# Expert rows gathered in quarters and transposed on VectorE, expert results scattered to token and pick order

## The chip, the cores and the metric

The program runs on one core of a Trainium2 chip. Its time is the device time of one execution in microseconds, from launch to the last store. The core's engines are named as the profile names them: PE (TensorE, with PEld for its weight loads), DVE (VectorE), ACT (ScalarE), POOL (GpSimd) and SP (SyncE, which here only issues DMAs). Sixteen DMA engines serve two queues: q1, which SP feeds and whose descriptors the hardware writes, and q0, which POOL feeds and whose descriptors software writes.

## The reference

Two layers, each with four token mixers on a residual stream of 512 tokens by 1024 channels in float32, a mixture of experts, a gated per-layer embedding and a layer norm. The change touches the experts. What they compute, cut to the core:

```python
scores = sigmoid(x2d @ router_w)                      # 512 tokens x 64 experts
_, top_idx = top_k(scores + router_bias, 8)
top_w = top_s / top_s.sum(-1) * 2.5
# for each expert e, over the tokens that picked it:
h = silu(xs @ w_gate[e]) * (xs @ w_up[e])             # 1024 -> 256
y = (h @ w_down[e]) * wts                             # 256 -> 1024
routed = segment_sum(y, token)                        # 8 rows are added per token
shared = (silu(x2d @ sh_gate) * (x2d @ sh_up)) @ sh_down
return routed + shared
```

There are 4096 picks per layer (512 tokens, 8 each), and 64 experts of 3 MB of weights each (gate, up and down of 1 MB).

## The kernel before

Each layer is three phases with a barrier between them: `build_mixers`, `build_experts`, `build_finish`. Between the last two, `build_more_rounds` looks at the largest number of tokens that one expert has and runs extra rounds only if it is above 96; in the profiled execution they do not run.

`build_experts` begins with `routing_plan`, a list of steps that sets the order on all engines: x is transposed (`xt`), the router's scores are made and the 8 best experts marked in `sel` (`rt`), the shared expert runs in four token tiles (`sg`, `sh`, `sd`), and among its steps DVE draws, for each expert, the list of its tokens (`lt`, twelve `pk` steps of 8 tokens, `lo`), while `cnt` and `places` work out in which row of the result each token's picks will lie. `lo` gives `token_col`: for each pass and each partition a token number, or 512 for an empty place.

Then come 48 passes. A pass has 128 rows of the 6144 (64 experts with 96 places each) and so holds rows of two experts (`pass_parts`). About 85 of the 128 rows are tokens and the rest are empty. In each pass p:

- POOL gathers the rows of x with one indirect DMA of 4 KB per row into `xg[p % 2]` (empty places are out of bounds and skipped). It waits for `x_full[1]` of pass p-2.
- PE transposes them into two PSUM banks (`flip_x`, line 2158), ACT and DVE copy one bank each into `xgT` (`take_x`).
- PE multiplies by the gate and up weights (`gate_up`), ACT takes the silu (`gate`), DVE multiplies (`hidden`), PE transposes the product (in `body`), ACT copies it, PE multiplies by the down weights, and ACT and DVE copy half of the result each into `y[p % 2]`.
- SP stores the 128 rows of `y` in one DMA of 512 KB, empty rows too, and loads weights: gate and up of expert e+6 when the last pass of expert e has used its slot (`gu_full`), down of expert e+5 after that pass's last product (`y_full`).

PE's order in `body(p)` is: transpose of the hidden rows of p, `gate_up(p+1)`, `flip_x(p+2)`, the down product of p. DVE's order is `hidden(p+1)`, `take_x(p+2)`, then the copy of `y` of pass p. Weights arrive 8 KB per partition and DMA.

`build_finish` adds the embedding's product (PE: `pg`, `pp`), and for each of four token tiles eight rows of results times their weights: for three tiles on DVE (`rows`), for the last one on PE with diagonal matrices (`row_sums`). POOL gathers these rows, 32 indirect DMAs of 128 rows, through 18 buffers.

Of the kernel before, what the change touches and what calls it, by code (L numbers as in the profile page):

```python
# [19 lines left out]
F32 = mybir.dt.float32  # L20
# [35 lines left out]
def shape_constants():  # L56
# [29 lines left out]
        "before": (p[:, None] < p[None, :]).astype(f),  # L86
        "expert_code": np.broadcast_to(np.arange(1, n_exp + 1), (P, n_exp)).astype(f),
        "token_id": (np.arange(4)[None, :] * P + p[:, None]).astype(np.int32),
        "token_rank": np.broadcast_to((seq - tok).astype(f), (n_exp, seq)),
        "no_token": np.full((P, ROUNDS * SLOTS * n_exp // P), seq, np.int32),  # L90
# [199 lines left out]
def build_mixers(nc, ctx, T, layer, W, keep, sem):  # L290
# [11 lines left out]
    centre, half_swap = keep["centre"], keep["half_swap"]  # L302
# [99 lines left out]
    slot_loaded = [sem(f"weights_in_slot{n}") for n in range(WSLOTS)]  # L402
    params_in, alibi_in, s5_in, ln_in = (
# [41 lines left out]
    def _(eng):  # L445
# [40 lines left out]
        eng.dma_start(rope[:, 1, :], T["rope_sin"]).then_inc(rope_in, 16)  # L486
        for step in plan:
# [645 lines left out]
    def _(eng):  # L1133
# [21 lines left out]
        for step in plan:  # L1155
# [20 lines left out]
            elif kind == "krs":  # L1176
# [3 lines left out]
                eng.wait_ge(act_bank_copied, A.nth(("kr",)))  # L1180
                chain(b[:, :], [(half_swap[:, :], kr)]).then_inc(dve_bank_full, 1)
# [340 lines left out]
def routing_plan():  # L1522
# [4 lines left out]
    steps += pk[6:8] + [("cnt", 0), ("sg", 2)] + pk[8:9] + [("sd", 1, 0), ("sd", 1, 1), ("sh", 2)] + pk[9:12]  # L1527
    steps += [("sg", 3), ("lo",), ("cnt", 1), ("cnt", 2), ("sd", 2, 0), ("sd", 2, 1), ("cnt", 3), ("tot",), ("sh", 3), ("sd", 3, 0)]
    return steps + [("first_x",), ("sd", 3, 1), ("places",)]

def build_token_table(nc, ctx, T, keep, sem):

    token_id = ctx.enter_context(nc.sbuf_tensor("token_id", [P, 4], I32))
    cleared, ids_in, listed = sem("token_table_cleared"), sem("token_ids_in"), sem("tokens_listed")
    block = ctx.enter_context(nc.Block())

    @block.gpsimd
    def _(eng):
        eng.dma_start(T["token_table"].rearrange("(p n) o -> p (n o)", p=P), T["no_token"]).then_inc(cleared, 16)
        eng.dma_start(token_id[:, :], T["token_id"]).then_inc(ids_in, 16)  # L1540
        eng.wait_ge(cleared, 16)
# [8 lines left out]
def build_more_rounds(nc, T, layer, W, keep):  # L1550
# [4 lines left out]
    with nc.If(most > SLOTS):  # L1555
        phase(nc, build_token_table, T, keep)
        with nc.Fori(1, ROUNDS) as r:
            with nc.If(most > r * SLOTS):
                phase(nc, build_late_round, T, layer, W, keep, r)
                phase(nc, build_combination, T, keep)  # L1560
# [1051 lines left out]
```

## Time and profile before

| | |
|---|---|
| median of 3 runs | 3088.24 us (3081.64 to 3093.36) |
| the profiled execution's own time | 3083.72 us |
| its span in the profile | 3082.2 us |
| granted TensorE clock, mean | 0.981 of 2.4 GHz |
| PE busy | 2941.1 us, 95% of the span |
| routing, shared expert (first layer) | about 786 to 852 us |
| the 48 passes (first layer) | about 852 to 1433 us |
| finish (first layer) | about 1444 to 1540 us |

The two layers run the same code and have the same shape in the profile, the second one 1539 us later. PE's busy share says little by itself here, because PE can be busy while the DMA engines are busy too; the slices below it show both by time. "DMA share" is the mean over the 16 DMA engines of the time that their packets took, and it can read slightly above 1, since a packet's time includes some overlap with its neighbour's.

### The profile page before, as it was taken

The page shows a single profiled execution, that of the slowest core. Times are in us where ns is not written, and L with a number is a line of the kernel's source. Part 1 is how long each engine was busy: PE and PEld are TensorE (multiplying, and loading weights), DVE is VectorE, ACT ScalarE, POOL GpSimd, SP SyncE. Part 2 cuts the span into 40 slices and gives each one's busy share as a digit, 9 for nine tenths or more (in the row PEclk, how much of TensorE's full clock was granted, in tenths as well). Part 3 has the DMA queues.
Part 4 walks back from the last instruction along what each step waited for, and adds up shares of the span by engine and source line. Part 5 has one row for each costly group of instructions (what it writes and reads, how often), then busy time and mean ns, then how long its engine had stood idle before and what let it go on. Part 6 is the DMA issues. An engine that isn't in the chain of part 4 may idle for free. (4 is left out here: it accounts for less than half of the span.)

```text
span 3082.2 us, 38285 instructions
## 1 busy us (share of the span) xinstructions
PE 2941.1 (95%) x15256; PEld 1356.1 (44%) x15256; DVE 887.8 (29%) x1606; ACT 568.7 (18%) x1200; POOL 415.0 (13%) x572
## 2 busy tenths in 40 slices
PE   8999999899799999998989999998998999999988
PEld 3546544447433333333345465454474333333333
DVE  1112375213521111111711123762135211111117
ACT  2231232110111111111121312321101111111111
POOL 1000067000010000002210000670000100000022
PEclk9999999999999999999999999999999999999999
DMA  7121152330779999997461211523307799999974
GB/s 157 55 68 56 41 106 62 55 115 22 310 299 417 417 418 416 418 419 274 183 129 55 68 55 49 98 62 55 122 15 316 305 418 417 417 417 418 418 273 176
DMA packets 225350, 662.14 MB, mean 215 GB/s; under 512 B 46432, under 2 KB 126976, under 8 KB 175744
## 3 DMA queue, kind: packets, MB, share of 16 engines
q1 hardware_dynamic: 199104, 583.84, 50.5%
q0 software_dynamic: 26048, 75.63, 7.7%
q8 instruction: 128, 2.10, 0.3%
q14 instruction: 70, 0.57, 0.1%
HBM read 614.37 MB, written 61.80 MB: 219 GB/s over the span
## 5 line engine op out<-in xcount | busy, mean ns | idle before, releaser
L1139 PE MATMUL act_bank<-xT,wring 128*128 128x512 f32 (+1 forms) x1728 | 768.1, 598 | 3.9 <-DMA wring<-in_w_in_dram 1.8
L2182 PE MATMUL expert_gu_bank<-expert_w_gu,expert_rows_T 128*32 128x512 f32 (+1 forms) x5120 | 679.5, 594 | 0.0
L1139 PEld LDWEIGHTS act_bank<-xT,wring 128*128 128x128 f32 (+1 forms) x1728 | 321.3, 189 | 409.9 <-issue 407.1
L2182 PEld LDWEIGHTS expert_gu_bank<-expert_w_gu,expert_rows_T 128*32 128x32 f32 (+1 forms) x5120 | 197.6, 115 | 408.5 <-issue 397.1
L2213 PE MATMUL expert_y_bank<-expert_w_dn,expert_hidden 128*32 128x512 f32 (+1 forms) x2560 | 349.9, 596 | 0.9 <-ACT expert_hidden L1996 0.9
L1953 POOL DMA_INDIRECT expert_xg<-x_scratch,expert_token_col x96 | 97.4, 1015 | 1109.9 <-PE expert_x_bank L2156 979.2
L2017 DVE TENSOR_TENSOR expert_hidden<-expert_hidden,expert_gu_bank 128x256 f32<-128x256 f32 x96 | 40.4, 421 | 676.8 <-ACT expert_hidden L1966 676.8
L2213 PEld LDWEIGHTS expert_y_bank<-expert_w_dn,expert_hidden 128*32 128x32 f32 (+1 forms) x2560 | 93.9, 115 | 183.8 <-issue 171.4
L982 DVE SCALAR_TENSOR_TENSOR thm<-thm,dve_bank 128x512 f32<-128x512 f32 x64 | 44.1, 688 | 395.6 <-PE dve_bank L1139 395.1
L1966 ACT ACTIVATE expert_hidden<-expert_gu_bank 128x256 f32<-128x256 f32 x96 | 36.8, 383 | 643.2 <-PE expert_gu_bank L2182 643.2
L2143 DVE COPY expert_rows_out<-expert_y_bank 128x512 f32<-128x512 f32 x96 | 66.4, 692 | 269.2 <-PE expert_y_bank L2213 269.0
L2459 PE MATMUL finish_act_bank<-expert_w_gu,x1T 128*128 128x512 f32 x256 | 117.1, 612 | 21.7 <-PEq L1568 21.7
L2156 PEld LDWEIGHTS expert_x_bank<-ident,expert_xg 128*128 128x128 f32 x768 | 93.1, 194 | 80.5 <-issue 77.9
L1139 PE MATMUL act_bank<-wring,mixT 128*128 128x256 f32 x512 | 111.0, 379 | 3.2 <-issue 3.2
L2156 PE MATMUL expert_x_bank<-ident,expert_xg 128*128 128x128 f32 x768 | 111.3, 288 | 0.9 <-DMA expert_xg<-x_scratch,expert_token_col 0.9
L777 ACT ACTIVATE thm<-act_bank 128x512 f32<-128x512 f32 x64 | 38.1, 595 | 397.0 <-PE act_bank L1139 396.6
L1139 PEld LDWEIGHTS act_bank<-wring,mixT 128*128 128x128 f32 x512 | 97.1, 190 | 17.9 <-issue 4.8
L521 POOL DMA_DIRECT2D work<-const_alibi_dram x2 | 1.1, 575 | 727.3 <-DVE cgT L973 727.3
L2459 PEld LDWEIGHTS finish_act_bank<-expert_w_gu,x1T 128*128 128x128 f32 x256 | 50.4, 198 | 86.8 <-issue 85.9
L2004 ACT COPY expert_rows_out<-expert_y_bank 128x512 f32<-128x512 f32 x96 | 56.2, 585 | 168.9 <-PE expert_y_bank L2213 163.8
L1139 PE MATMUL act_bank<-work 128*128 128x128 f32 (+7 forms) x288 | 69.6, 363 | 5.6 <-DVE work L882 1.8
L2013 DVE COPY expert_rows_T<-expert_x_bank 128x512 f32<-128x512 f32 x96 | 66.4, 692 | 23.5 <-PE expert_x_bank L2156 23.5
(371 smaller groups left out, 2805.6 us busy)
## 6 DMA issues: line engine op xcount, KB each, us to landing
expert_w_gu<-in_exp_w_gate_dram SPq DMA_DIRECT2D x128, 1024.0 KB, 15.4
expert_w_gu<-in_exp_w_up_dram SPq DMA_DIRECT2D x128, 1024.0 KB, 19.5
expert_w_dn<-in_exp_w_down_dram SPq DMA_DIRECT2D x128, 1024.0 KB, 14.8
wring<-in_w_in_dram SPq DMA_DIRECT2D x50, 1024.0 KB, 5.4
y_scratch<-expert_rows_out SPq DMA_DIRECT2D x96, 512.0 KB, 15.1
wring<-in_w_branch_dram SPq DMA_DIRECT2D x12, 1024.0 KB, 5.0
wring<-in_w_out_dram SPq DMA_DIRECT2D x8, 1024.0 KB, 5.1
expert_w_gu<-in_ple_gate_w_dram SPq DMA_DIRECT2D x4, 2048.0 KB, 21.5
```

Of the source, the lines that this page charges most:

```text
L777: act(eng.activation(thm[:, m % 2, :], b[:, :], ACT.Tanh, scale=0.5).then_inc(act_bank_copied, 1), act_bank_copied)
L982: dve(stt(thm[:, m % 2, :], thm[:, m % 2, :], 1.0, b[:, :], ALU.add, ALU.mult).then_inc(dve_bank_copied, 1), dve_bank_copied)
L1139: ins = mm(out, lhs, rhs, start=n == 0, stop=n == len(pairs) - 1)
L1953: pool.indirect_dma_start(xg[:, p % 2, :], None, T["x1_dram"], bass.IndirectOffsetOnAxis(token_col[:, c:c + 1], 0), bounds_check=511, oob_ ...
L2004: act.copy(y[:, p % 2, 0:512], by[0][:, :]).then_inc(y_copied[0], 1)
L2013: eng.tensor_copy(xgT[:, p % 2, 4:8, :].rearrange("p a b -> p (a b)"), bx[1][:, :]).then_inc(x_copied[1], 1)
L2017: eng.tensor_tensor(h[:, p % 2, :], silu[:, p % 2, :], bg[p % 2][:, 256:512], ALU.mult).then_inc(h_ready, 1)
L2143: eng.tensor_copy(y[:, p % 2, 512:1024], by[1][:, :]).then_inc(y_copied[1], 1)
L2156: return pe.transpose(out, src, ident[:, :])
L2182: ins = mm(bg[b][c:c + n, :].rearrange("p (a n) -> p a n", a=2), xgT[:, b, k, c:c + n], w_gu[:, e % R, :, k, :], start=k == 0, stop=k == 7)
L2213: ins = mm(by[n][c:c + m, :], hT[:, k, c:c + m], w_dn[:, e % D, k, 512 * n:512 * n + 512], start=k == 0, stop=k == 1)
L2459: ins = mm(out, lhs, rhs, start=n == 0, stop=n == len(pairs) - 1)
```

## The change

**Gather and transpose.** x in DRAM is looked at as 2048 quarter rows of 1 KB. POOL issues four indirect DMAs per pass. DMA b brings the rows of places 32b to 32b+31 in such a way that quarter q of each row lies on partitions 32q to 32q+31. Four DVE transposes of 32 by 32 blocks (`turn_x`) then give `xgT` directly in SBUF. `flip_x` on PE, both `take_x` copies and their two PSUM banks are gone; the banks join the rings of the routing steps.

**Results.** A row's number is now its token times 8 plus its pick. POOL scatters the rows of each pass by that number with one indirect DMA, and empty rows are out of bounds and left out. The finish phase reads its rows with plain DMAs that SP issues. `cnt` and `places` are gone; the number is made with three small DVE operations per token tile in `rt`, one more drawing step in `pk`, and a spread copy. The path for more than 96 tokens of an expert is simplified; it does not run here.

**Tables.** `centre` and `half_swap` are loaded in each layer's mixer phase instead of once at the start.

```diff
+        quarters = T["x1_dram"].rearrange("t (q n) -> (t q) n", q=4)
+        def gather(p):
+            if p >= 2:
+                pool.wait_ge(x_turned, p - 1)
+            for b in range(4):
+                pool.indirect_dma_start(xg[:, p % 2, b, :], None, quarters, bass.IndirectOffsetOnAxis(piece[:, 4 * p + b:4 * p + b + 1], 0),
+                                        bounds_check=2047, oob_is_err=False).then_inc(x_in[p % 2], 16)
+        for p in range(4):
+            gather(p)
+        pool.wait_ge(picks_ready, 5)
         for p in range(PASSES):
-            if p >= 2:
-                pool.wait_ge(x_full[1], p - 1)
-            c = p % 3 * (PASSES // 3) + p // 3
-            pool.indirect_dma_start(xg[:, p % 2, :], None, T["x1_dram"], ...)
+            if p + 4 < PASSES:
+                gather(p + 4)
+            for n in range(2):
+                pool.wait_ge(y_copied[n], p + 1)
+            pool.indirect_dma_start(T["y_dram"], bass.IndirectOffsetOnAxis(row_pick[:, p:p + 1], 0), y[:, p % 2, :], None,
+                                    bounds_check=4095, oob_is_err=False).then_inc(y_stored[p % 2], 16)
...
-            for n in range(2):
-                sp.wait_ge(y_copied[n], p + 1)
-            load(y_rows[p * P:(p + 1) * P], y[:, p % 2, :], y_stored[p % 2])
...
+        def turn_x(p):
+            eng.wait_ge(x_in[p % 2], 64 * (p // 2 + 1))
+            if p >= 2:
+                eng.wait_ge(gu_full, p - 1)
+            for b in range(4):
+                ins = eng.transpose(xgT[:, p % 2, :, 32 * b:32 * b + 32], xg[:, p % 2, b, :].rearrange("p (m k) -> p k m", k=8))
+            ins.then_inc(x_turned, 1)
...
-            if p + 2 < PASSES:
-                flip_x(p + 2)
...
             elif kind == "lo":
+                dve(ts(picks.rearrange("p (e g) -> p g e", g=3), by_group, -1.0, 4096.0, ALU.mult, ALU.add).then_inc(dve_bank_copied, 1), dve_bank_copied)
+                dve(ts(piece[:, :], picks, 3, 2, ALU.logical_shift_right, ALU.logical_shift_left).then_inc(dve_done, 1), dve_done)
+                dve(tt(piece[:, :], piece[:, :], quarter[:, :].to_broadcast((P, 4 * PASSES)), ALU.bitwise_or).then_inc(picks_ready, 1), picks_ready)
+                for g in range(4):
+                    dve(eng.tensor_copy(row_pick[32 * g:32 * g + 32, :], picks[32 * g:32 * g + 32, g::4]).then_inc(picks_ready, 1), picks_ready)
...
+        picked = T["y_dram"].rearrange("(i p k) d -> i k p d", i=4, k=TOP_K)
+                load(rows[n % NB], picked[i, k], row_in[n % NB])
-                pool.indirect_dma_start(rows[n % NB], None, y_rows,
-                                        bass.IndirectOffsetOnAxis(keep["pick_row"][:, i, k:k + 1], 0)).then_inc(row_in[n % NB], 16)
```

How the instructions stand, first on PE from the last routing steps to the first passes. `expert_gu_bank<-expert_w_gu,expert_rows_T` is `gate_up`, `expert_x_bank` is `flip_x`, `expert_h_bank` the transpose of hidden rows, `expert_rows_out,expert_rows_T` the shared expert's `sd`, and the forms with `ones` are `cnt` and `tot`. Before:

```order
L2152 MATMUL expert_gu_bank<-expert_hidden 128x64
L2152 MATMUL expert_y_bank<-expert_hidden,ones 128x64 x4
L2156 MATMUL expert_h_bank<-ident,expert_rows_T 128x128 x2
L2152 MATMUL expert_gu_bank<-expert_rows_out,expert_rows_T 128x512 x2
L2156 MATMUL expert_x_bank<-ident,expert_xg 128x128 x8
L2152 MATMUL expert_gu_bank<-expert_rows_out,expert_rows_T 128x512 x2
L2182 MATMUL expert_gu_bank<-expert_w_gu,expert_rows_T 32x512 x32
L2156 MATMUL expert_x_bank<-ident,expert_xg 128x128 x8
L2156 MATMUL expert_h_bank<-ident,expert_hidden 128x128 x2
L2182 MATMUL expert_gu_bank<-expert_w_gu,expert_rows_T 64x512 x16
L2156 MATMUL expert_x_bank<-ident,expert_xg 128x128 x8
L2213 MATMUL expert_y_bank<-expert_w_dn,expert_hidden 32x512 x16
```

And after the change, the same place:

```order
L2142 MATMUL route_bank<-expert_hidden,ones 128x64 x4
L2146 MATMUL expert_h_bank<-ident,expert_rows_T 128x128 x2
L2142 MATMUL expert_gu_bank<-expert_rows_out,expert_rows_T 128x512 x4
L2159 MATMUL expert_gu_bank<-expert_w_gu,expert_rows_T 32x512 x32
L2146 MATMUL expert_h_bank<-ident,expert_hidden 128x128 x2
L2159 MATMUL expert_gu_bank<-expert_w_gu,expert_rows_T 64x512 x16
L2188 MATMUL expert_y_bank<-expert_w_dn,expert_hidden 32x512 x16
```

The eight transposes of each pass have left PE, and nothing has come in their place; a pass is now the hidden transpose, `gate_up` and the down product.

On DVE, in the steady passes, `expert_hidden<-expert_hidden,expert_gu_bank` is `hidden`, then comes the x step, and `expert_rows_out<-expert_y_bank` is the copy of `y`. Before:

```order
L2017 TENSOR_TENSOR expert_hidden<-expert_hidden,expert_gu_bank 128x256
L2013 COPY expert_rows_T<-expert_x_bank 128x512
L2143 COPY expert_rows_out<-expert_y_bank 128x512
L2017 TENSOR_TENSOR expert_hidden<-expert_hidden,expert_gu_bank 128x256
L2013 COPY expert_rows_T<-expert_x_bank 128x512
```

After:

```order
L2026 TENSOR_TENSOR expert_hidden<-expert_hidden,expert_gu_bank 128x256
L2021 STREAM_TRANSPOSE expert_rows_T<-expert_xg 128x8x32 x4
L2133 COPY expert_rows_out<-expert_y_bank 128x512
L2026 TENSOR_TENSOR expert_hidden<-expert_hidden,expert_gu_bank 128x256
L2021 STREAM_TRANSPOSE expert_rows_T<-expert_xg 128x8x32 x4
```

One copy from PSUM has become four transposes from SBUF, at the same place in the order, between `hidden` and the copy of `y`.

On POOL, the passes after the change (before it, this was one row, 48 gathers of 128x1024 one after the other):

```order
L1953 DMA expert_xg<-x_scratch,expert_piece 128x256 x20
L1964 DMA y_scratch<-expert_rows_out,expert_row_pick 4096x1024
L1953 DMA expert_xg<-x_scratch,expert_piece 128x256 x4
L1964 DMA y_scratch<-expert_rows_out,expert_row_pick 4096x1024
L1953 DMA expert_xg<-x_scratch,expert_piece 128x256 x4
```

POOL issues five indirect DMAs per pass instead of one, and the store of results has moved from SP's queue to behind the gathers in POOL's.

## Rows read from the trace of the kernel before

**Rows 1.** The profile's page: DMA share in 40 slices of 77 us, in tenths.

```profile
DMA  7121152330779999997461211523307799999974
```

**Rows 2.** Busy time by stretch: PE, PEld, DVE, ACT, POOL, clock, DMA share, GB/s.

```profile
786.00:852.00 66.00, 60.06 (x259) 35.12 (x257) 38.40 (x107) 13.02 (x20) 4.20 (x5) 0.98 0.93 368
852.00:1433.50 581.50, 580.25 (x4313) 206.38 (x4312) 96.76 (x168) 91.87 (x191) 45.66 (x46) 1.00 0.97 394
...
860.00:880.00 20.00, 20.00 (x145) 7.27 (x144) 6.54 (x10) 2.90 (x7) 2.42 (x2) 1.00 0.65 225
```

**Rows 3.** Timeline of one steady pass: start, duration (us), instruction, idle before.

```profile
920.62 0.50 PE L2156 MATMUL expert_h_bank<-ident,expert_hidden 128*128 128x128 f32 x2
...
921.05 7.07 PE L2182 MATMUL expert_gu_bank<-expert_w_gu,expert_rows_T 128*32 128x512 f32 x64
...
928.06 1.16 PE L2156 MATMUL expert_x_bank<-ident,expert_xg 128*128 128x128 f32 x8
...
928.61 0.42 DVE L2017 TENSOR_TENSOR expert_hidden<-expert_hidden,expert_gu_bank 128x256 f32<-128x256 f32 x1 [7.18 <-ACT expert_hidden L1966]
...
929.15 3.64 PE L2213 MATMUL expert_y_bank<-expert_w_dn,expert_hidden 128*32 128x512 f32 x32
929.25 0.69 DVE L2013 COPY expert_rows_T<-expert_x_bank 128x512 f32<-128x512 f32 x1 [0.22 <-PE expert_x_bank L2156]
929.99 0.99 POOL L1953 DMA_INDIRECT expert_xg<-x_scratch,expert_token_col  x1 [11.12 <-PE expert_x_bank L2156]
...
932.72 0.51 PE L2156 MATMUL expert_h_bank<-ident,expert_hidden 128*128 128x128 f32 x2
```

**Rows 4.** DMA queues in 940 to 1360 us: packets, MB, share.

```profile
q1 hardware_dynamic: 24825, 162.49, 93.6%
q0 software_dynamic: 4995, 12.37, 7.5%
q8 instruction: 25, 0.41, 0.4%
```

**Rows 5.** Up weights, issue to landing: 920 to 1000, then 1280 to 1360.

```profile
DMA to landing us min/median/max: 14.9/18.1/20.5
...
DMA to landing us min/median/max: 19.3/23.3/26.7
```

**Rows 6.** DMA queues in 1502 to 1540 us, where out rows of 4 KB are stored.

```profile
q1 hardware_dynamic: 432, 1.57, 10.2%
```

**Rows 7.** DMA queues in 640 to 720 us, where packets are of 1 KB.

```profile
q1 hardware_dynamic: 4388, 4.46, 16.7%
```

**Rows 8.** Gathers of expert rows, issue to landing: at 851, then 940 to 1360.

```profile
DMA to landing us min/median/max: 3.7/3.7/3.7
...
DMA to landing us min/median/max: 7.8/8.5/10.0
```

**Rows 9.** Timeline: first gather, first transposes on PE, first pass.

```profile
841.05 1.08 POOL L1953 DMA_INDIRECT expert_xg<-x_scratch,expert_token_col  x1 [53.74 <-DVE expert_code L2079]
...
849.21 1.16 PE L2156 MATMUL expert_x_bank<-ident,expert_xg 128*128 128x128 f32 x8 [0.51 <-DMA expert_xg<-x_scratch,expert_token_col]
...
852.02 7.07 PE L2182 MATMUL expert_gu_bank<-expert_w_gu,expert_rows_T 128*32 128x512 f32 x64
```

**Rows 10.** Timeline: issue of the last down weights, and the last down product.

```profile
1406.33 3.83 SPq L1892 DMA_DIRECT2D expert_w_dn<-in_exp_w_down_dram  x1
...
1429.07 3.64 PE L2213 MATMUL expert_y_bank<-expert_w_dn,expert_hidden 128*32 128x512 f32 x32 [0.46 <-ACT expert_hidden L1996]
```

**Rows 11.** The last down weights' way, issue to landing.

```profile
DMA to landing us min/median/max: 17.1/17.1/17.1
```

**Rows 12.** DMA issues in 1433 to 1447 us: the last result store.

```profile
y_scratch<-expert_rows_out SPq DMA_DIRECT2D x1, 512.0 KB, 2.6
```

**Rows 13.** Groups in the finish: embedding products, and a pass of DVE over 1024.

```profile
L2459 PE MATMUL finish_dve_bank<-expert_w_gu 128*128 128x512 f32 x32 | 15.8, 617 | 2.1 <-DMA expert_w_gu<-in_ple_w_dram 2.1
...
L1515 DVE TENSOR_SCALAR x_now<-x_now,finish_mv,finish_rstd 128x1024 f32<-128x1024 f32 x4 | 3.2, 811 | 0.1
```

More of the change, by code:

```diff
@@ L1679, in body @@
                 gather(e + 2, j % 2)
+            store(e, i, j)
         expert_loop(pool, body)
@@ L1805, in pass_parts @@
     return [(e + 2, 0, 32), (e + 3, 32, 32), (e + 3, 64, 32), (e + 3, 96, 32)]
-def list_parts(first):
-    taken = [96 * m - P * first for m in range(4)]
-    return [(m, c, n, c - taken[m]) for m, c, n in pass_parts(first)]
+QUARTER = 256
 def last_pass(e):
@@ L1873, in build_experts @@
     x_in = [sem(f"x_in{n}") for n in range(2)]
[L1874 removed]
+    x_turned, spread_ready = sem("xT_ready"), sem("lists_spread")
     gu_full, silu_done, h_ready, h_full, h_copied = (
@@ L2134, in _ @@
             if p + 2 < PASSES:
-                take_x(p + 2)
+                turn_x(p + 2)
             if p < 2:
@@ L2247, in _ @@
             elif kind == "lt":
-                pe.wait_ge(chosen, 4)
+                pe.wait_ge(valued, 4)
                 for i in range(4):
-                    ins = flip(V.bank(step)[0:n_exp, toks(i)], sel[:, i, :])
+                    ins = flip(V.bank(step)[0:n_exp, toks(i)], left[:, i, :])
                 ins.then_inc(dve_bank_full, 1)
             elif kind == "lo":
-                pe.wait_ge(listed, PICKS)
-                for first in range(3):
-                    for m, c, n, place0 in list_parts(first):
-                        ins = mm(V.bank(step)[c:c + n, first * (PASSES // 3):(first + 1) * (PASSES // 3)], lists[:, place0:place0 + n],
-                                 ident[0:n_exp, m:n_exp:4], start=True, stop=True)
@@ L2258, in _ @@
-                ins.then_inc(dve_bank_full, 1)
-            elif kind == "cnt":
-                i = a[0]
-                pe.wait_ge(chosen, i + 1)
-                pe.wait_ge(tables_in, 32)
-                chain(V.bank(step)[:, 0:64], [(ones[:, :], sel[:, j, :]) for j in range(i)] + [(before, sel[:, i, :])]).then_inc(dve_bank_full, 1)
+                pe.wait_ge(spread_ready, 1)
+                for g in range(3):
+                    ins = mm(V.bank(step)[:, g * n_exp:(g + 1) * n_exp], spread[:, toks(g)], ident[0:n_exp, 0:n_exp], start=True, stop=True)
@@ L2367, in _ @@
         load(ln_b[:, :], W["ln2_b"][layer].partition_broadcast(P), ln_in)
+        picked = T["y_dram"].rearrange("(i p k) d -> i k p d", i=4, k=TOP_K)
+        for i in range(4):
+            for k in range(TOP_K):
+                n = i * TOP_K + k
+                if n >= NB:
+                    eng.wait_ge(added, n - NB + 1)
+                load(rows[n % NB], picked[i, k], row_in[n % NB])
         for i in range(4):
```

285 lines of the change are left out of this document (99 added, 186 removed).

## The prediction, made before the changed kernel ran

> **What bounds the kernel now.** I read the page first: DMA share by slices [rows 1], beside PE's 95%. The slices show two stretches of some 600 us, one per layer, in which the DMA engines are at 0.9 or more; everywhere else they are mostly idle. These stretches are the expert passes. The busy times by stretch say the same in numbers [rows 2]: from 852 to 1433.5 us PE is busy 580 of 581.5 us and the DMA share is 0.97. So one question decides this change: PE and the DMA engines are both full, and what happens if one of them is relieved?
>
> The timeline of a pass [rows 3] gives PE's side. From one transpose of hidden rows to the next are 932.72 - 920.62 = 12.10 us, and the starts leave no gap: 0.43 hidden transpose, 7.01 gate and up, 1.09 x transposes (`flip_x`), 3.57 down. PE waits for nobody. ACT, DVE and POOL wait for PE.
>
> The queue totals [rows 4] give the DMA side. In 420 us (34.7 passes) the shares add up to 101.5%, that is 12.28 us of packet time per pass of 12.10 us. The queue is full. It is even a little over: from the window around 960 us to the one around 1320 us the median time from issue to landing of the up weights grows from 18.1 to 23.3 us [rows 5], 5.2 us in 29.7 passes, 0.17 us per pass. PE does not feel it, because a slot is refilled several passes before its use. So the passes are PE bound by a hair, with the DMA engines right behind.
>
> **Part 1, PE loses `flip_x`.** 1.09 us per pass. A pass could take 11.01 us; over 47 of them 51 us per layer.
>
> **Part 2, the DMA work of a pass.** Prices of one packet on one engine, from three rows. A row of 4 KB: 10.2% of 38 us times 16 engines is 62 us for 1.57 MB, 384 rows, so 0.161 us [rows 6]. A packet of 1 KB: 16.7% of 80 us times 16 is 214 us for 4388 packets, 0.049 us [rows 7]. A left-out place or a semaphore write: q0 has 12.37 MB in the pass window, 3020 rows, and 4995 packets; 7.5% of 420 us times 16 is 504 us, less 3020 times 0.161 leaves 18 us for 1975 packets, 0.009 us [rows 4]. So left-out rows do cost nearly nothing, and the change can do what it says. Taking the rows out of q1 (128 times 0.161 per pass) leaves 0.314 us for a packet of 8 KB of weights.
> - Removed: q0's 0.91 us per pass and the stores' 128 x 0.161 / 16 = 1.29 us; together 2.20.
> - Added, per pass: 85.3 rows x 4 quarters x 0.049, 85.3 scattered rows x 0.161, and 294 small packets (five DMAs with 43 places and 16 semaphore writes each) x 0.009; together 32.9 us over 16 engines, 2.06 us.
> - Net: -0.14 us. The smaller stores save 0.43, the quarters and their small packets give most of it back.
>
> 12.28 - 0.14 = 12.14 of packet time, which at the share of 1.015 that the full queue shows is 11.96 us. By the growing landing times, which tell of the engine that ends last, the need was 12.10 + 0.17, and becomes 12.13. I take the middle: 12.05 us per pass, DMA bound, where PE would need 11.01. So nearly all of part 1 becomes PE's waiting. Passes: -0.05 x 47 = -2 us per layer, bounds -7 and +1.
>
> **Part 3, how much lead can be spent.** The last down weights were issued at 1406.33 and landed 17.1 us later [rows 10, 11], at 1423.4; their product starts at 1429.07. So at the end of the layer there are 5.7 us of lead that a faster PE can use. I take 2 of them (the second rival says why not all).
>
> **Part 4, DVE.** The copy of 0.69 us becomes four transposes of 128x256 from SBUF. No transpose on DVE is in the trace. Nearest rows: 128x1024 from SBUF in 0.81 us [rows 13], 512 columns from PSUM in 0.69 us, so 1.4 for 1024 [rows 3]; upper bound twice that, 2.8 us, if the strided reading costs double. I take 1.4: four instructions with one input each, as the PSUM copy, and two of those make 1024 columns. Cover: `hidden` ends at 929.03; without `flip_x` the down product starts at 928.06, and `gate_up` of the next pass 3.57 + 0.43 us later, at 932.06. So the transposes have 3.0 us before PE would notice, and both bounds fit; price if they do not: the excess per pass. Behind them on DVE is the copy of `y`, which waits for the down product anyway (931.6).
>
> The Trainium skill ("VectorE: DVE Perf Modes", The three transpose paths) gives 311 ns for a 128x128 bf16 transpose on DVE and says that it works on 32x32 blocks only. Eight of these would be an estimated 2.5 us, and the part would still cost nothing.
>
> **Part 5, POOL and its queue.** POOL issues five DMAs per pass at 0.99 us [rows 3], some 5 to 7 us of 12. Free. The gathers of pass p+4 start when `turn_x(p+2)` is done and are wanted two passes, 24 us, later; the scatter behind them has about 20 us until the copy of pass p+2 wants its buffer. The queue is the question. A gather lands in 3.7 us beside an idle queue and in 8.5 beside a full one [rows 8]. It is 144 packets (4995 in 34.7 passes [rows 4]), nine per engine; if each gives way to one 8 KB packet of weights, that is 9 x 0.314 = 2.8 us, and the other 2 us are weights already handed to the engine. I read it as turn by turn.
>
> **Part 6, start and end of the stage.** First x: gather issued at 841.05, there at 849.21, first pass at 852.02 [rows 9]. Now four must be issued, the fourth some 4 us later, and it lands 3.7 to 8.2 us after that: 849 to 853, and 1.4 us of transposes. PE needs no `cnt` steps and has its shared work done sooner. Bounds 0 and +4, I take +1. The added drawing step and copy on DVE (some 2 us beside the removed `cnt` steps) end before PE has done the last shared gate and up product, and `half_swap`, loaded in the mixers, is wanted long after the first weights: 0 for both; if that cover were gone, 1 to 2 us per layer. End: the last store took 2.6 us [rows 12]; a scatter costs the gather's 3.7 to 8.5: +1 to +6, I take +2, since weights are no longer under way.
>
> **Part 7, finish.** PE bound (two products fill it). POOL's gathers no longer compete with the load of `ple_w`, for which PE waited 2.1 us [rows 13]: -2, bounds -2 and 0. Row loads come as plain DMAs in SP's order; they are needed late.
>
> **Sum per layer:** passes -2, lead -2, start +1, last scatter +2, finish -2, makes -3; small savings of the shorter first phase make -1 for the program. Twice -3 and -1 is -7: 3083.7 becomes 3077. The shown median is 3088.2, 0.15% above that execution; on its scale **3081 us**. A difference under 0.5% (15 us) can hardly be told from none here, and this one is.
>
> **Rivals.**
> - *Fast: the DMA work falls at once and the lead is spent.* Then a pass is 11.96 (-7), all 5.7 us of lead go, and the engines' idle time when the first slots come free (share 0.65 in 860 to 880, 7 us [rows 2]) shrinks by 3, as PE frees slots faster. -16, and +1 for the rest: twice -15, -30, 3056 us. For it: landing times leave much slack for x. Against: the turns. The Trainium skill ("DMA: Bandwidth & Descriptors", Queues, rings and completion order; SWDGE vs HWDGE vs iDMA) says that an engine changes queues only after a whole packet, of up to 4096 B preferably and often 9 to 17 descriptors. By that rule four quarters pass in one turn, and this case is the one.
> - *Slow: POOL's queue loses its turns.* It now has 45 packets per engine and pass (32 quarters, 8 rows, 5 semaphore writes) instead of 9. Turn by turn beside weights that is 45 x 0.314 + 2.06 = 16.2 us per pass, more than any pass. The weights need only 32 packets per pass, so they run ahead until their slots are full, and then x catches up. As long as some queue has work the engines lose nothing, and 12.05 stands. The point where it turns: x late by more than DVE's 3.0 us of cover stops `y`'s copy, PE, and with PE the release of slots, and then the engines idle. If they idle 0.3 to 0.5 us per pass, a pass is 12.4 to 12.5: +14 to +21 per layer, some +36 in all, 3120 us. This decides the sign.
> - *PE bound.* If the engines can deliver 4.89 MB (4.19 of weights, 0.35 in, 0.35 out) in 11.01 us, 444 GB/s, the whole 51 us per layer are gained: 2985 us. The full queue moves 175 MB in 420 us, 416 GB/s [rows 4]. Hardly.
>
> The same page (Specifications) puts the fabric's ceiling at 435 GB/s, which would shut this case out as well.
>
> **Chances.** Forecast 0.42 (3065 to 3100), fast 0.28, slow 0.25, PE bound 0.03, something else 0.02. Leaving out the extremes, the range is 3046 to 3122 us. Faster by over 0.5%: fast, PE bound and the forecast's edge, 0.36. Slower: slow and the rest, 0.26. Within: 0.38.
>
> **What would show it.** Right: a mean pass of 12.0 to 12.1 us with PE gaps of about 1 us per pass, and a DMA share at or above 1.0 with about 404 GB/s (4.89 MB in 12.1). Parts: DVE transposes of 1.4 us in all, gathers landing in 12 to 16 us instead of 8.5, first pass near 853 us of its layer, no wait for `ple_w`. PE's gaps ended by weights speak for the fast case, gaps ended by DVE's transposes that wait for x for the slow one; a DMA share under 0.97 in mid-stage is the mark of the latter. I am wrong if packets of 1 KB cost more than 0.049 us when they alternate with 8 KB ones: each further 0.01 us is 0.2 us per pass, 20 us for the program.

## The result, and the profile after

The kernel before takes 3087.9 us (median of 14 runs), the changed kernel 3100.0 us (14 runs): a ratio of 1.0037, 95% interval 1.0026 to 1.0048. The forecast was 3081, a gain of 7 us; the change costs 11.4 us by this ratio. The profiled execution of the changed kernel spans 3099.3 us at a clock of 0.970.

I divided both traces at the same instructions. Times in us, first and second layer:

| part | before | after | difference |
|---|---|---|---|
| mixers (first x transposes to the first of the routing) | 773.6 / 775.7 | 783.0 / 786.5 | +9.4 / +10.8 |
| routing, to the first gate and up product | 66.6 / 66.3 | 67.0 / 68.2 | +0.4 / +1.9 |
| passes, to the end of the last down product | 580.7 / 580.7 | 576.9 / 574.0 | -3.8 / -6.7 |
| to the first product of the finish | 11.1 / 10.6 | 14.4 / 15.3 | +3.4 / +4.7 |
| finish, to the end of the row sums | 89.7 / 87.5 | 87.6 / 87.2 | -2.0 / -0.3 |

Everything from the routing on adds up to -2.4 us. The loss lies in the mixers, for which the forecast had 0.

Each column is one execution, and the traces of the experiments below show how far its rows can be trusted. With the old experts and finish (the kernel before and experiments 2 and 11), the passes take 580.7 us in all six layers and the way to the finish 10.4 to 11.3 us. With those of the changed kernel it is 572.9 to 576.9 us and 14.0 to 15.8. These two differences are clear. The routing takes 66.3 to 68.4 us with the old code and 65.7 to 68.9 with the new, the finish 86.6 to 89.7 and 86.4 to 87.9, so the differences of these two rows can't be told from none.

First the passes, by stretches of the changed kernel (columns as in [rows 2]):

```profile
861.50:1438.50 577.00, 537.65 (x3936) 175.55 (x3936) 162.51 (x296) 64.47 (x144) 235.51 (x232) 0.98 0.96 383
860.00:880.00 20.00, 15.75 (x98) 5.34 (x98) 4.55 (x9) 0.76 (x2) 10.00 (x10) 0.91 0.40 144
```

PE is busy 537.7 of 577.0 us, where [rows 2] had 580.3 of 581.5. Its work fell by 43 us and the stage by 4 to 7. The DMA queues between 940 and 1360 us, and what PE waited for in the passes:

```profile
DMA packets 31902, 171.87 MB, mean 409 GB/s; under 512 B 7802, under 2 KB 7854, under 8 KB 14031
q1 hardware_dynamic: 20069, 146.15, 85.3%
q0 software_dynamic: 11802, 25.27, 15.7%
...
expert_w_gu<-in_exp_w_up_dram SPq DMA_DIRECT2D x47, 1024.0 KB, 31.8
```

```profile
PE expert_gu_bank L2159 <- issue: 32.8, 20, 2.8
PE expert_gu_bank L2159 <- DVE expert_rows_T L2021: 4.5, 2, 2.8
PE expert_y_bank L2188 <- DMA expert_w_dn<-in_exp_w_down_dram: 3.7, 1, 3.7
```

The shares add up to 101.0% beside 101.1% for q1 and q0 in [rows 4]: as full as before. The first line also tells how the quarters travel. Only 52 packets lie between 512 B and 2 KB, and 6177 between 2 and 8 KB: quarters of 1 KB do not go one by one, most go four to a packet of 4 KB. Up weights now take 31.8 us to land, where [rows 5] had 18.1 to 23.3. Twenty gaps of up to 2.8 us are booked under "issue"; the experiments below say whose they are.

Then the mixers. SyncE's queue in the first layer and PE around its first `half_swap` product, in the changed kernel:

```profile
14.42 37.10 SPq L461 DMA_DIRECT2D wring<-in_w_in_dram  x8
...
52.60 1.09 SPq L484 DMA_DIRECT2D rope<-const_rope_cos_dram  x1
...
54.21 0.44 SPq L486 DMA_DIRECT2D half_swap<-const_half_swap_dram  x1
54.70 0.47 SPq L487 DMA_DIRECT2D centre<-const_centre_dram  x1
...
60.21 2.05 PE L1140 MATMUL dve_bank<-work,half_swap 128*128 128x512 f32 x2 [5.25 <-DMA centre<-const_centre_dram]
```

The eight weight loads ahead of the tables occupy SyncE for 37.1 us, until 51.5. It is not their bytes that take so long. They are 256 KB each, 2 MB in all, and for 16 of these microseconds the DMA engines move next to nothing. In 26 to 42 us (queues as in [rows 4], then the one weight load issued before and still under way, with its size and its time to landing):

```profile
q0 software_dynamic: 104, 0.02, 96.3%
q1 hardware_dynamic: 310, 0.08, 13.9%
...
wring<-in_w_in_dram SPq DMA_DIRECT2D x1, 256.0 KB, 28.8
```

The engines' time goes to 104 packets of GpSimd's queue, 2.4 us each. They belong to small loads of 4 to 8 KB whose elements of 4 bytes lie apart in DRAM (`s_a_re`, `s_a_im`, `s_log_dt`); the last of them, issued by 24.4, lands at 46.9. Meanwhile SyncE stands at a single one of its eight issues for 21.8 us. The kernel before has the same stretch. No run here takes these small loads away, so that they are what holds SyncE is read from the trace and not shown by an experiment.

So two tables of 64 KB that are the last of the first loads are issued at 54.2 and 54.7 and land 5.5 us later, while PE wants them at 55. It stands idle for 5.25 us. In the kernel before, the same product follows its forerunner at once, and the row that could have warned me is there too:

```profile
14.35 37.59 SPq L462 DMA_DIRECT2D wring<-in_w_in_dram  x8
...
53.36 1.05 SPq L485 DMA_DIRECT2D rope<-const_rope_cos_dram  x1
...
55.73 1.10 PE L1139 MATMUL dve_bank<-work,half_swap 128*128 128x512 f32 x2
```

The idle time has a sequel. Two products take 2.05 us instead of 1.10. By stretch, after and then before (the column ahead of the DMA share is the granted clock):

```profile
50.00:60.00 10.00, 4.96 (x12) 1.90 (x10) 7.63 (x5) 1.27 (x2) 0.00 (x0) 0.94 1.14 296
60.00:70.00 10.00, 9.79 (x17) 4.33 (x18) 1.98 (x3) 0.00 (x0) 0.00 (x0) 0.72 0.58 183
```

```profile
50.00:60.00 10.00, 10.00 (x24) 4.29 (x23) 7.71 (x4) 1.27 (x2) 0.00 (x0) 1.00 1.04 288
60.00:70.00 10.00, 10.00 (x25) 4.41 (x24) 2.76 (x5) 2.35 (x4) 0.00 (x0) 1.00 0.56 181
```

PE had stood still for 5.25 us, and then the granted clock is at the lower of its two levels, 1.2 GHz, for 6.8 us (58.8 to 65.6); in the second layer, after 5.15 us without work, for 3.4 us. The Trainium skill ("TensorE: Matmul & The Clock Gate", HAM oscillation) says that a wait for a DMA between two pieces of matmul work can make the engine throttle again and start the next piece cold; this trace agrees, with 2.05 us for two products that had taken 1.10. Comparing the start of each matmul of the two traces, the changed kernel's lag grows by 8.0 us from 50 to 75 us, and by 6.9 in the second layer.

### The profile page after: what moved, and what is told of

Same layout as the page of the kernel before. It is cut to its first block and busy times, and to the rows that moved or that the text cites. A ratio compares the mean times of both kernels' runs of the same rounds, so it can differ in the third digit from the quotient of the medians.

```text
span 3099.3 us, 37441 instructions
## 1 busy us (share of the span) xinstructions
PE 2858.1 (92%) x14420; PEld 1288.1 (42%) x14420; DVE 1035.5 (33%) x1874; ACT 512.8 (17%) x1104; POOL 736.8 (24%) x892
## 5 line engine op out<-in xcount | busy, mean ns | idle before, releaser
L2159 PE MATMUL expert_gu_bank<-expert_w_gu,expert_rows_T 128*32 128x512 f32 (+1 forms) x5120 | 694.8, 606 | 71.1 <-issue 62.1
L1953 POOL DMA_INDIRECT expert_xg<-x_scratch,expert_piece x384 | 389.3, 1014 | 699.9 <-DVE expert_rows_T L2021 496.5
L2159 PEld LDWEIGHTS expert_gu_bank<-expert_w_gu,expert_rows_T 128*32 128x32 f32 (+1 forms) x5120 | 217.4, 117 | 478.0 <-issue 471.5
L2021 DVE STREAM_TRANSPOSE expert_rows_T<-expert_xg 128x256 f32<-128x256 f32 x384 | 214.6, 617 | 2.5 <-DMA expert_xg<-x_scratch,expert_piece 2.5
L2188 PEld LDWEIGHTS expert_y_bank<-expert_w_dn,expert_hidden 128*32 128x32 f32 (+1 forms) x2560 | 102.3, 116 | 246.2 <-issue 246.2
L1964 POOL DMA_INDIRECT y_scratch<-expert_rows_out,expert_row_pick x96 | 98.0, 1020 | 100.3 <-DVE expert_rows_out L2133 73.5
L1140 PEld LDWEIGHTS act_bank<-wring,mixT 128*128 128x128 f32 x512 | 97.1, 190 | 17.9 <-issue 4.8
## 6 DMA issues: line engine op xcount, KB each, us to landing
expert_w_dn<-y_scratch SPq DMA_DIRECT2D x40, 512.0 KB, 12.3
```

What stands on the lines that cost most here:

```text
L1140: ins = mm(out, lhs, rhs, start=n == 0, stop=n == len(pairs) - 1)
L1953: pool.indirect_dma_start(xg[:, p % 2, b, :], None, quarters, bass.IndirectOffsetOnAxis(piece[:, 4 * p + b:4 * p + b + 1], 0), bounds_chec ...
L1964: pool.indirect_dma_start(T["y_dram"], bass.IndirectOffsetOnAxis(row_pick[:, p:p + 1], 0), y[:, p % 2, :], None, bounds_check=4095, oob_is ...
L2021: ins = eng.transpose(xgT[:, p % 2, :, 32 * b:32 * b + 32], xg[:, p % 2, b, :].rearrange("p (m k) -> p k m", k=8))
L2159: ins = mm(bg[b][c:c + n, :].rearrange("p (a n) -> p a n", a=2), xgT[:, b, k, c:c + n], w_gu[:, e % R, :, k, :], start=k == 0, stop=k == 7)
L2188: ins = mm(by[n][c:c + m, :], hT[:, k, c:c + m], w_dn[:, e % D, k, 512 * n:512 * n + 512], start=k == 0, stop=k == 1)
```

## Experiments

**1. The tables early.** The changed kernel, with the two loads at the head of GpSimd's list:

```
-        eng.dma_start(half_swap[:, :], T["half_swap"]).then_inc(mats_in, 16)
-        eng.dma_start(centre[:, :], T["centre"]).then_inc(mats_in, 16)
+        load(half_swap[:, :], T["half_swap"], mats_in)
+        load(centre[:, :], T["centre"], mats_in)
```

> The changed kernel with one thing altered: half_swap and centre are loaded at the head of GpSimd's list of small loads in the mixers, not behind the first weights on SyncE's queue. Theory 1 (the two tables come late: 5.3 us of waiting per layer, then a stretch at the granted clock of 0.5, then DVE and GpSimd meeting at another place): the mixers fall from 783.0 and 786.5 us to those of the kernel before, 773.6 and 775.7, within 1.5 us each; the whole time is 3078 to 3086 us on the scale where before is 3088 and after 3100, a ratio to before of 0.997 to 0.9995. Theory 2 (the mixers are longer for another reason, the tables as buffers of the phase or the routing of loads): they stay above 780 us and the ratio stays above 1.002. Theory 3 (only the wait of 5.3 us goes, the later losses are not its consequence): about 3089, ratio 1.000.

Measured: ratio to before 0.9986 (0.9974 to 0.9999), 0.0051 or 15.8 us below the changed kernel. The total lies in the range of theory 1, and the upper end of its interval just under theory 3's 1.000. In the trace the load is issued early and the wait is gone:

```profile
12.15 0.73 POOL L520 DMA_DIRECT2D half_swap<-const_half_swap_dram  x1 [11.56 <-POOLq L2438]
12.87 0.60 POOL L520 DMA_DIRECT2D centre<-const_centre_dram  x1
...
55.39 1.10 PE L1140 MATMUL dve_bank<-work,half_swap 128*128 128x512 f32 x2
```

My number for the mixers missed: 780.2 and 778.7 us, not 773.6 and 775.7 within 1.5. The next runs say why.

**2. The late tables alone**, in the kernel before: the same two lines behind the rope tables on SyncE, `pe.wait_ge(mats_in, 32)` ahead of the product, nothing else.

> The kernel before with the table part of the change alone: half_swap and centre are buffers of the mixers and are loaded in every layer behind the first weights and the rope tables on SyncE's queue. Experts and finish as before. Theory 1 (late tables cost the wait, the half clock and the shifted meeting of DVE and GpSimd): mixers of 782 to 787 us, whole time plus 14 to 22 us, ratio 1.0045 to 1.007. Theory 3 (the wait alone is theirs): plus 10 to 11 us, ratio 1.0035. Theory 2 (they are not the cause): ratio below 1.002.

Measured: 1.0058 (1.0040 to 1.0076), plus 17.9 us. Mixers of 788.8 and 783.5 us. PE waits 6.1 us, the clock in 60 to 70 us is 0.68, and the lag grows by 8.6 and 7.9 us between 50 and 75. So the table part, by itself, costs what the changed kernel lost, seen from both sides: 15.8 and 17.9 us, of which the wait and the low clock directly are 14.9 to 16.5.

```profile
55.02 0.52 SPq L488 DMA_DIRECT2D half_swap<-const_half_swap_dram  x1
55.58 0.55 SPq L489 DMA_DIRECT2D centre<-const_centre_dram  x1
...
61.54 2.04 PE L1142 MATMUL dve_bank<-work,half_swap 128*128 128x512 f32 x2 [6.13 <-DMA centre<-const_centre_dram]
```

**3. The wait filled with work.** Tables late as in the changed kernel:

```
+                for _ in range(6):
+                    chain(b[:, :], [(ident[:, :], kr)])
                 eng.wait_ge(mats_in, 32)
```

> The changed kernel, tables as late as there, but TensorE computes six products of ident and kr (128x512, some 5 us in all) into the bank of the half_swap product while it waits; they are overwritten. This takes the idle time away and leaves the lateness. Theory 1, part clock (the granted clock fell to 0.5 because TensorE stood idle for 5 us): the clock stays at 1.0 between 55 and 66 us of the layer, the shift there is 5 us and no longer 7 to 8, and the whole is 3 to 6 us faster than the changed kernel, ratio to before 1.0018 to 1.0027. Rival (the clock falls there anyway, or the filling costs what it saves): no difference from the changed kernel, ratio 1.0033 to 1.0041.

Measured: 1.0029 (1.0014 to 1.0043), between the ranges of the theory and of the rival; its interval overlaps that of the changed kernel, so the time alone doesn't decide. The trace does, in the first layer:

```profile
50.00:60.00 10.00, 10.00 (x24) 4.29 (x23) 7.61 (x4) 1.27 (x2) 0.00 (x0) 1.00 1.14 285
60.00:70.00 10.00, 9.92 (x24) 4.17 (x23) 3.23 (x5) 0.30 (x1) 0.00 (x0) 1.00 0.65 207
```

The clock stays at 1.00, and the lag grows by 5.5 us instead of 8.0. In the second layer the tables came later still, PE stood idle for another 1.96 us after the filling, and the clock of that stretch is 0.83, 3.4 us at the lower level: lag +9.1. So the low clock follows the idle time and not the lateness, and in the first layer it is 2.5 us of the 8.

**What fell: the later steps.** My first reading had a third part. Some 3 us more are lost between 440 and 485 us of the changed kernel, where PE waits for VectorE's softmax (here at 454.49, 0.45 us), while small operations of VectorE run beside GpSimd's; I took this for a consequence of the late tables. Over the two layers of fourteen traces (the two kernels and all twelve runs) the lag grows there by 2.8 to 3.4 us in 20 of 28, with early tables and late ones, and it does not in 8, among them both layers of the filled wait and of the profiled execution of before. The tables-early run has it in both layers, the run with half of the down weights (below), whose mixers are the same code, in one: 773.9 and 776.7 us. So this belongs to the execution and not to the change: the profile of before happened to be free of it in both layers, and 5 us of the +20.2 in the table above are that.

**4. Is the pass bound by the DMA engines?** Tables early, and less to load:

```
+            if e >= D:
+                dst, src = dst[:, 0:1, :], src[:, 0:1, :]
```

> Tables early as in the first run, and from the fifth expert on only half of each down weight is loaded (the other half of the slot keeps what an earlier expert left, so the results are those of wrong weights): 0.67 MB less per pass of 4.89 MB, 1.6 us at 410 GB/s. Tables early alone has 12.25 us per pass. DMA bound, as forecast: a pass falls to TensorE's own 11.0 to 11.2 us, the passes of a layer from 576 to about 525 us, the whole to some 2985 us. Rival (GpSimd's queue or DVE's transposes, 2.5 us per pass, set the pass): the passes stay above 565 us and the whole above 3060.

Only the first layer can be read (with wrong rows the routing of the second fills late rounds, hence the whole of 4271 us). Its passes take 531.9 us, 574.3 with tables early:

```profile
852.00:1384.00 532.00, 528.80 (x3936) 163.41 (x3936) 162.47 (x297) 64.36 (x144) 234.19 (x231) 1.00 0.93 358
```

PE is busy 528.8 of 532.0 us with GpSimd and VectorE doing all they did, and of the 32.8 us of gaps that the changed kernel had under "issue" none is left. The bytes were the limit; the expected 525 was 7 too low.

**5. PE given its work back**: eight transposes of `ident` in each pass, where `flip_x` stood.

> Tables early, and TensorE computes eight transposes of ident (128x128, 1.09 us in all) in each pass, where flip_x stood before; their result is used by nobody. DMA bound, as forecast: TensorE's gaps take up nearly all of it; a pass becomes 12.10 to 12.3 us, the passes of a layer 579 to 584 us, the whole 10 to 20 us above tables early, ratio 1.002 to 1.005. This tells how much of the 51 us per layer that flip_x gave free was really had: 5 to 10. Rival (TensorE is on the path in most passes): plus 25 us or more per layer.

Measured: 1.0026 (1.0013 to 1.0039), passes of 580.9 us in both layers, PE busy 577.7 of them. So 51 us per layer less work for PE were worth 6.5 us, 12.3 in the program, as expected.

**6. Half of VectorE's transposes** (`for b in range(4 if p < 2 else 2)`), first layer:

> Tables early, and from the third pass on VectorE transposes only two of the four 128x256 parts (the other half of x transposed stays what it was, so the experts compute on wrong rows; only the first layer is to be read). VectorE's 2.5 us per pass becomes 1.2. DMA bound: the passes of the first layer stay at 573 to 576 us. Rival (the transposes, 2.5 us and not the 1.4 of the forecast, reach over their cover and cost part of TensorE's gaps): they fall by 10 us or more.

Passes of 573.4 us beside 574.3. The transposes are hidden at the 2.5 us that they take.

**7. What a transpose costs.** `"p (k m) -> p k m"` as the source in place of `"p (m k) -> p k m"`:

> Tables early, and VectorE's transposes read each quarter row in plain order and not with a step of eight elements (the channels of x then stand in another order than those of the weights, so the results are wrong; only the first layer is to be read). If the stride costs: 617 ns of a 128x256 transpose fall towards the 200 ns per 256 columns of the plain copies. If the block transposition itself costs: 617 ns stay. In either case the passes stay at 573 to 576 us.

The row of the changed kernel's page and that of this run:

```profile
L2021 DVE STREAM_TRANSPOSE expert_rows_T<-expert_xg 128x256 f32<-128x256 f32 x384 | 214.6, 617 | 2.5 <-DMA expert_xg<-x_scratch,expert_piece 2.5
```

```profile
L2021 DVE STREAM_TRANSPOSE expert_rows_T<-expert_xg 128x256 f32<-128x256 f32 x143 | 50.7, 411 | 0.0
```

Neither expectation in full: 617 ns become 411. A third of the price is the step of eight elements. Passes of 573.1 us.

**8. The scatter alone**: rows of 4 KB gathered, `flip_x` and its copies restored, results scattered (tables early).

> Tables early; results scattered in token and pick order as in the changed kernel, but x gathered in rows of 4 KB and transposed by TensorE with copies by ScalarE and VectorE, as before the change: the scatter alone. Theory (the DMA engines set the changed kernel's pass, TensorE the one before): TensorE needs 12.10 us per pass again, the packets only some 11.9, so the passes of a layer take 579 to 582 us (574 with the quarters), TensorE shows no gaps, the DMA share is 0.97 to 1.0. One gather in place of four: first pass 1 to 3 us sooner. Whole: 3 to 11 us above tables early, ratio to before 0.9995 to 1.002. Rival (the scatters themselves stop TensorE, by VectorE's and ScalarE's waits for a free result buffer): gaps of over 0.2 us per pass and passes over 585 us.

Measured: 1.0079 (1.0058 to 1.0099), 29 us above tables early; 11 was the most I had allowed. The passes came out as expected, 580.8 us in both layers with PE never waiting:

```profile
859.80:1440.60 580.80, 580.32 (x4312) 207.11 (x4312) 93.38 (x154) 92.02 (x191) 93.65 (x92) 1.00 0.94 380
```

What I missed stands behind the last scatter:

```profile
1442.19 0.97 POOL L1964 DMA_INDIRECT y_scratch<-expert_rows_out,expert_row_pick  x1 [3.58 <-DVE expert_rows_out L2140]
...
1460.34 1.19 PE L2404 MATMUL finish_act_bank<-expert_w_gu,x1T 128*128 128x512 f32 x1 [19.74 <-PEq L1549]
```

PE waits 19.7 us, tables early 14.6. In the traces the two programs are 23.6 us apart: 12.8 us in the passes, 10.3 us here. Between the landing at 1444.9 and the barrier the trace has one record of GpSimd, the drain of its queue at the end of a phase, of 7.90 us. With the quarters the same record is 2.43 us. Before the change it was 10.1 us and cost nothing, as GpSimd had issued its last gather long before (it ran from 1389.9). This cost of the change stands in no line of the diff: the engine that issues the last store has its drain on the path. What sets its length stays open: 2.0 to 2.4 us after 240 DMAs of the stage, 7.9 after 96, 10.1 after 48, but 12.4 after the 192 gathers of the next experiment. The first pass was not sooner either (68.0 and 69.3 us after the routing's start, 67.2 and 68.3 with quarters, no more apart than executions of one program): PE has the x transposes to do again.

**9. The quarters alone**: results stored in blocks of 128 rows by SyncE (tables early), first layer.

> Tables early; x in quarters and transposed by VectorE as in the changed kernel, but the results of a pass are stored as one block of 128 rows by SyncE, empty rows too, and not in token and pick order (so the finish adds up wrong rows; only the first layer is to be read): the quarters alone, without the scatter. DMA bound: a pass has 0.4 us more packets (128 x 0.161 / 16 = 1.29 for 0.86 of rows and some 0.03 of small packets), the passes of the first layer grow from 574 to 590 to 595 us. Rival (scatter and store cost the same): 573 to 577. At the end no scatter is waited for: first product of the finish 2 to 4 us sooner after the last down product than the 14.6 us of tables early.

Passes of 590.4 us, and the finish begins 11.2 us after the last down product. Both expected: the scatter in place of the stores is worth 16 us per layer where DMA is the limit, and 3.4 us of them go back at the end. The packets of the empty rows alone had been reckoned at some 19 us. But the run alters a second thing, the queue of the stores, and in 940 to 1360 us VectorE waits 186 us for a result buffer, which it never does there in the kernel before:

```profile
L2132 DVE COPY expert_rows_out<-expert_y_bank 128x512 f32<-128x512 f32 x35 | 24.2, 692 | 188.0 <-DMA y_scratch<-expert_rows_out 186.0 <-PE expert_y_bank L2187 2.0
```

In this stage PE waits 12.5 us ahead of down products, in seven waits. So how much of the 16 us is the empty rows, and how much the stores' place behind the weights on SyncE, is not separated.

**10. `ple_gate` last.** In tables early the two loads hold SyncE from 1390.5 to 1410.6, ahead of the last down weights. They moved behind:

```
                     load_dn(e + D)
+                if e + D == n_exp - 1:
+                    for half in range(2):
+                        load(keep["ple_gate"][half], ple_gate[:, :, 512 * half:512 * half + 512], ple_in)
```

> Tables early, and the two loads of ple_gate (4 MB, some 10 us of all DMA engines, wanted only in the finish) are issued after the last down weights, not ahead of them. In tables early they hold SyncE's queue from 1390.5 to 1410.6, the last down weights are issued at 1410.62 and TensorE waits 3.27 us for them in the last pass; the pass before has 1.0 us of a gap, the one before that 2.0. Theory 4 (the missing lead at the end of the stage is this blocked queue): TensorE waits for no down weights at the end, passes 3 to 6 us shorter per layer (568.5 to 571.5), ratio to before 0.9950 to 0.9968. Rival (the DMA engines are full to the end anyway, so that order does not matter; or ple_gate then comes too late for the finish): passes of 573 to 575, ratio as tables early, 0.9986.

Measured: 0.9969 (0.9955 to 0.9984), passes of 571.4 and 569.9 us (574.3 and 574.5 before this edit). The two ratios' intervals overlap; the passes do not, as the six layers that have them as in the changed kernel take 572.9 us or more. The lines of the changed kernel, then of this run:

```profile
1392.30 19.39 SPq L1896 DMA_DIRECT2D expert_w_gu<-in_ple_gate_w_dram  x2
...
1411.79 4.79 SPq L1896 DMA_DIRECT2D expert_w_dn<-in_exp_w_down_dram  x1
...
1431.99 6.48 PE L2188 MATMUL expert_y_bank<-expert_w_dn,expert_hidden 128*32 128x512 f32 x32 [3.72 <-DMA expert_w_dn<-in_exp_w_down_dram]
```

```profile
1386.95 13.55 SPq L1896 DMA_DIRECT2D expert_w_dn<-in_exp_w_down_dram  x2
...
1400.69 9.40 SPq L1896 DMA_DIRECT2D expert_w_gu<-in_ple_gate_w_dram  x2
...
1423.96 3.64 PE L2188 MATMUL expert_y_bank<-expert_w_dn,expert_hidden 128*32 128x512 f32 x32 [0.46 <-ACT expert_hidden L2002]
```

**11. The same edit in the kernel before.**

> The kernel before, with ple_gate loaded after the last down weights, as in the earlier run on the changed kernel. There TensorE sets the pass and its last down weights come 5.7 us ahead of their product: nothing to gain, passes of 580.7 us as before, ratio 0.999 to 1.001. So the blocked queue at the end would be a cost that only the change has made visible. Rival (ple_gate first costs TensorE time in either kernel, or ple_gate last delays the stores and the finish): passes shorter by over 2 us, or the finish later by over 2 us, ratio outside 0.998 to 1.002.

Measured: 1.0002 (0.9985 to 1.0019), passes of 580.7 us. A queue blocked at the end cost nothing while PE set the pace; the change has made it count.

**12. All together**, with a semaphore for each quarter of the first pass:

> Tables early, ple_gate last, and for the first pass each of the four quarter gathers has its own semaphore, so that VectorE transposes a quarter as soon as it is there. In tables early the four transposes began at 856.78 when the last quarter was there, and TensorE waited 2.84 us for them at 859.11. Theory: three of the four transposes (1.85 us) go beside the later gathers: first pass 1.5 to 1.9 us sooner per layer, ratio 0.001 below ple_gate last. Rival (the quarters land together, whatever the order of issue): no gain, the same as ple_gate last.

Measured: 0.9957 (0.9944 to 0.9970), 3074.5 us: faster than both kernels. But 0.0012 below experiment 10 is within both intervals, and the trace speaks for the rival: the four transposes still begin together, at 857.49, because an addition into `x_now`, which waits for PE until 856.77, stands ahead of them on VectorE. So the new semaphores are not shown to gain anything. The 0.0080 below the changed kernel are the tables and `ple_gate`; the 0.0043 below the kernel before are what the change itself gives once its tables are early (0.0014), and `ple_gate`.

## Why the prediction was wrong

- **The tables** ("wanted long after the first weights: 0 ...; if that cover were gone, 1 to 2 us per layer") is the step that failed, in sign of the result and in size. They are wanted 0.7 us after their issue, and cost 8.0 and 6.9 us per layer in the trace, 15.8 us in the program by experiment 1. I had read when the queue's head is wanted and not how long it holds what stands behind. And the bound was the transfer alone; the clock that follows an idle PE was not in it.
- **Part 1** (PE could take 11.01 us) holds: 531.9 us for 48 passes, 11.08 each, when bytes are taken away.
- **Part 2** (12.05 us per pass, DMA bound, -2 per layer): that the DMA engines bound the pass holds (shares as full, 409 GB/s, experiments 4, 5, 6). With part 3 it made -4; measured -3.8 and -6.7. The price of its main new term was wrong in kind. It had 341 quarter packets of 0.049 us per pass; they went four to a packet, and all of q0 took 1.88 us per pass (15.7% of 420 us over 35 passes) instead of 2.06. On the other side the 512 weight packets of a pass took 0.320 us each where before they had 0.315, 0.15 us more. That the net of -0.14 came out about right is luck.
- **Part 3** (2 of 5.7 us of lead) can't be told apart from part 2 by the stage's length. At the end of the stage the lead was overdrawn: PE waits 3.7 us for the last down weights, behind `ple_gate`. I had taken the 17.1 us to landing of [rows 11] for the changed kernel too. There `ple_gate` holds SyncE for 19.4 us instead of 12.0, and the last weights, issued at 1411.8, let PE go on at 1432.0, 20.2 us later.
- **Part 4** (four transposes 1.4 us) is too low: 2.47 us, inside the bounds of 0.81 and 2.8. The estimate of 2.5 us from the Trainium skill's 311 ns ("VectorE: DVE Perf Modes", The three transpose paths) agrees with this trace in the sum, but by chance: the figure is for bf16, and with a plain source the four transposes take 1.64 us (experiment 7). The cover held (experiment 6).
- **Part 5** (GpSimd and its queue are free): it issues for 235.5 of 577 us, and x stopped PE only at the first passes (4.5 us in two waits). The slow rival's 45 packets per engine and pass were 21 (11802 in 35 passes), as the quarters share packets. The scatters land in 8.7 us, as the gathers in [rows 8]; the forecast of 12 to 16 us for the gathers could not be read, since the profile lists no landing for them.
- **Part 6**: start +1, measured +0.4 and +1.9, within what executions differ by. The course of events is as described: the fourth quarter is issued at 856.4, PE waits 2.8 us. The last scatter +2, measured +3.4 and +4.7, inside the bounds of +1 and +6; the part that I didn't know is GpSimd's drain of 2.4 us.
- **Part 7** (-2): measured -2.0 and -0.3, and not shown to be the change's. The wait for `ple_w` is in neither layer of experiments 2 and 11 either, which keep the old finish (86.6 to 87.7 us); it belonged to the profiled execution of before. The forecast had taken one execution's wait for the kernel's.
- Of the rivals, PE bound is excluded by the passes of 574 us and more. The fast one had -16 per layer, and the parts that it names came to -4 and -7, although four quarters do pass in one packet, as it had argued. The slow one was wrong in its place: the time was lost to a blocked queue, SyncE's and not GpSimd's, and 800 us ahead of the passes. Without the late tables the ratio is 0.9986, 3084 us on the shown scale, 3 us from the forecast. Part of that nearness is luck: the passes gave more than forecast, the end of the stage cost more, and the finish gave less.

## What to carry to other kernels

A load costs from when its queue reaches it, not from when its turn in the program comes: before a small table is put behind other loads, read how long the issues ahead of it hold the queue (37 us here for 2 MB, in the trace of before), and when its first user wants it. Put small and early-wanted loads first or on another queue; put large and late-wanted ones last. When a queue is held with few bytes moving, look at what the other queue's packets are. When one of two full resources is relieved, the stage gains what the other leaves over (6.5 of 51 us here), and orders that cost nothing before begin to count.

## What was not expected of the hardware

- VectorE's transposition of 128x256 f32 takes 617 ns with a source step of eight elements, 411 ns with a plain source.
- GpSimd's drain at the end of a phase takes 2.0 to 12.4 us, and is on the path when GpSimd issues the stage's last DMA.
- After 5.3 us without work the granted clock was at the lower level for 6.8 us, in the second layer after 5.15 us for 3.4. With the wait filled it did not fall in the first layer; in the second, 1.96 us without work were left, and it fell for 3.4 us.
- In 26 to 42 us 104 packets of GpSimd's small loads took 2.4 us each, and the engines moved 0.10 MB. The eight weight loads of 256 KB of that time hold SyncE for 37 us.
- Two loads of `ple_gate` (2 MB each) hold SyncE for 12 us before ([rows 10] has the issue behind them) and 19 to 20 us after the change.
- Quarter rows of 1 KB that one indirect DMA gathers travel mostly as packets of 4 KB: 52 packets of 512 B to 2 KB beside 6177 of 2 to 8 KB.
